# Reordering the start-up weight loads and moving the sample preparation into the last FFN group of a hybrid decoder step

### What is the reference?

```python
# mod = silu(c) @ w_ada + b_ada, split in shift, scale, gate for both sub-layers
h = LN0(x) * (1 + scale1) + shift1
q, k, v, zu, zv = split(h @ w_in)
A = u * (tril(W_s) @ gv + b_s)             # chunked gating, u = gelu(zu), gv = LN(gelu(zv))
B = attention(q, k, v, window=128, sinks)  # sample rows also read cache_k_win, cache_v_win
x = LN1(alpha * x + gate1 * (concat(B, A) @ w_o))
h = LN0(x) * (1 + scale2) + shift2
x = LN2(alpha * x + gate2 * ((silu(h @ w_gate) * (h @ w_up)) @ w_down))
# sample outputs also hold the caches rolled by 8 rows
```

### What was edited?

The two large loads of w_in and w_o no longer stand ahead of the adaLN slices: w_in comes behind slices 0 to 2, and w_o behind slice 5, before slices 6 to 8. SAMPLE_PREP is called from inside the last prompt group's FFN, right after step (a) of its first tile, once bank 0 has been read. The recorder class also gets a tracking of PSUM accesses that is off in these runs and adds no instruction.

```diff
-        t_win = R.dma("pool", "w_in", w_in_sb[:], w_in.rearrange("(k p) n -> p k n", p=128))
-        t_wo = R.dma("pool", "w_o", w_o_sb[:], w_o.rearrange("(k p) n -> p k n", p=128))
...
+        for cc in range(3):
+            ada_load(cc)
+        t_win = R.dma("pool", "w_in", w_in_sb[:], w_in.rearrange("(k p) n -> p k n", p=128))
         for cc in range(6):
-            ada_load(cc)
             ada_compute(cc)
+            if cc + 3 < 6:
+                ada_load(cc + 3)
+            if cc == 2:
+                t_wo = R.dma("pool", "w_o", w_o_sb[:], w_o.rearrange("(k p) n -> p k n", p=128))
         t_ada = ada["last"]
         for cc in (6, 7, 8):
             ada_load(cc)
...
-        def ffn_group(ntiles, grp, x1_toks, y_dsts, ysem, h2_toks=None):
+        def ffn_group(ntiles, grp, x1_toks, y_dsts, ysem, h2_toks=None, post_hook=None):
...
             for kind_, t_ in order:
                 {"a": stage_a, "b": stage_b, "c": stage_c}[kind_](t_)
+                if post_hook is not None and kind_ == "a" and t_ == 0:
+                    post_hook(("dve", R.cnt["dve"]))
...
-        def SAMPLE_PREP():
+        def SAMPLE_PREP(bank0_free=None):
             t_ckb = R.dma("pool", "c_ck", ckb, ck.rearrange("b j c -> j b c"), [state.get("h2T_free")])
             t_cm = R.op("dve", lambda e: e.memset(cvb, 1.0), [state.get("hidT_free")])
             for h_ in range(2):
                 t_cvb[0] = R.dma("pool", "c_cv", cvb[:, :, h_, 0:64], cv[:, :, h_ * 64:(h_ + 1) * 64].rearrange("b j d -> j b d"), [t_cm])
             R.dma("sp", "roll", outk[:, 0:120, :], ck[:, 8:128, :])
             R.dma("sp", "roll", outv[:, 0:120, :], cv[:, 8:128, :])
-            tev = [state["pZ_free"], state.get("hidT_free")]
+            tev = [state["pZ_free"], state.get("hidT_free"), bank0_free]
...
-            ffn_group(4, 0, toks, [yp[...] for t_ in range(4)], "y", h2_toks)
+            ffn_group(4, 0, toks, [yp[...] for t_ in range(4)], "y", h2_toks,
+                      post_hook=(SAMPLE_PREP if g_ == 3 else None))
         tiles[17]["x1free"] = x1g_free[0]
-        SAMPLE_PREP()
         tk = mixer_tile(tiles[17], None)
```

More of the change, by code:

```diff
@@ L1 @@
+import os
 from contextlib import ExitStack
@@ L34, in __init__ @@
         self.dsem = {}
+        self.psum_acc = {}
+        self.track = bool(os.environ.get("KCHECK"))
     def _flat(self, deps, out):
@@ L77, in replay @@
     def replay(self, eng, e):
+        n = 0
+        acc = self.psum_acc.setdefault(eng, [])
         for it in self.ops[eng]:
@@ L81, in replay @@
             elif it[0] == "op":
-                it[1](e).then_inc(self.sem[eng], 1)
+                bi = it[1](e)
+                bi.then_inc(self.sem[eng], 1)
+                n += 1
+                if self.track:
+                    banks = set()
+                    for a in list(bi.ins.ins) + list(bi.ins.outs):
+                        if getattr(a, "memref", None) == "ps":
+                            es_ = 2 if "bfloat16" in str(a.dtype) else 4
+                            row = 16384 // es_
+                            col0 = a.offset % row
+                            ext = 1 + sum((c - 1) * abs(st) for st, c in list(a.ap)[1:])
+                            for b in range((col0 * es_) // 2048, ((col0 + ext - 1) * es_) // 2048 + 1):
+                                banks.add(b)
+                    if banks:
+                        acc.append((n, banks))
@@ L83, in replay, with check_psum @@
             else:
                 e.dma_start(out=it[1], in_=it[2]).then_inc(self.dsem[it[3]][0], 16)
+    def check_psum(self):
+        engs = list(self.ops)
+        pos = {k: 0 for k in engs}
+        cnt = {k: 0 for k in engs}
+        vc = {k: {x: 0 for x in engs} for k in engs}
+        hist = {k: {0: dict(vc[k])} for k in engs}
+        dcount = {}
+        progress = True
+        while progress:
+            progress = False
+            for eng in engs:
+                while pos[eng] < len(self.ops[eng]):
+                    it = self.ops[eng][pos[eng]]
+                    if it[0] == "wait":
+                        key, val = it[1], it[2]
+                        if key in cnt:
+                            if cnt[key] < val:
+                                break
+                            src = hist[key][val]
+                        else:
+                            if dcount.get(key, 0) < val:
+                                break
+                            src = hist[key][val]
+                        for x in engs:
+                            vc[eng][x] = max(vc[eng][x], src[x])
+                    elif it[0] == "op":
+                        cnt[eng] += 1
+                        vc[eng][eng] = cnt[eng]
+                        hist[eng][cnt[eng]] = dict(vc[eng])
+                    else:
+                        key = it[3]
+                        dcount[key] = dcount.get(key, 0) + 16
+                        hist.setdefault(key, {})[dcount[key]] = dict(vc[eng])
+                    pos[eng] += 1
+                    progress = True
+        assert all(pos[k] == len(self.ops[k]) for k in engs), "deadlock in recorded program"
+        import bisect
+        nbad = 0
+        per_bank = {}
+        for eng, lst in self.psum_acc.items():
+            for idx, banks in lst:
+                for b in banks:
+                    per_bank.setdefault(b, {}).setdefault(eng, []).append(idx)
+        for b, d in per_bank.items():
+            for E, xs in d.items():
+                for F, fs in d.items():
+                    if E == F:
+                        continue
+                    for x in xs:
+                        seen = hist[E][x][F]
+                        j = bisect.bisect_right(fs, seen)
+                        if j < len(fs) and hist[F][fs[j]][E] < x:
+                            nbad += 1
+                            if nbad <= 20:
+                                print("PSUM UNORDERED bank", b, E, x, "vs", F, fs[j])
+        print("check_psum: unordered pairs =", nbad)
+        return nbad
@@ L939, in build_nc @@
             h2_toks = [fds[t_ + 1]["th"] if (t_ < 3 and fds[t_ + 1] is not None) else None for t_ in range(4)]
-            ffn_group(4, 0, toks, [yp[(g_ * 4 + t_) * 128:(g_ * 4 + t_ + 1) * 128, :] for t_ in range(4)], "y", h2_toks)
+            ffn_group(4, 0, toks, [yp[(g_ * 4 + t_) * 128:(g_ * 4 + t_ + 1) * 128, :] for t_ in range(4)], "y", h2_toks,
+                      post_hook=(SAMPLE_PREP if g_ == 3 else None))
         tiles[17]["x1free"] = x1g_free[0]
-        SAMPLE_PREP()
         tk = mixer_tile(tiles[17], None)
@@ L968, in _ @@
                 R.replay("pool", e)
+        if R.track:
+            R.check_psum()
     return nc
```

### What did one profiled run look like?

The page is one execution under the profiler, slowest core; times in us unless marked ns, Lnnn a source line. Parts: engine busy times, 40 slices in busy tenths (PEclk is TensorE's granted clock), DMA queues, the critical chain, the costliest instruction groups (busy, mean ns, idle before and its releaser), DMA issues.

```text
span 1631.9 us, 17229 instructions; the slowest of 8 cores (1602.6 to 1631.9 us)
## 1 busy us (share of the span) xinstructions
PE 1061.1 (65%) x5686; PEld 502.3 (31%) x5686; DVE 528.7 (32%) x989; ACT 501.3 (31%) x910; POOL 239.4 (15%) x223
## 2 busy tenths in 40 slices
PE   0025778279968873998688569958872999062543
PEld 0012334134423331443233234423331443031430
DVE  1012445421055554211655522045555110404000
ACT  1004535421035553110655521035553110241100
POOL 1010000012141000211600012142000211700212
PEclk9996889689988985999888879988986999575575
DMA  9993632059728000996530049827000897390995
GB/s 172 167 162 55 82 50 41 0 64 140 120 65 117 13 14 1 113 132 104 105 51 27 1 48 143 121 67 125 14 17 1 102 132 115 99 111 3 119 150 92
DMA packets 159481, 132.83 MB, mean 81 GB/s; under 512 B 11377, under 2 KB 137457, under 8 KB 159362
## 3 DMA queue, kind: packets, MB, share of 16 engines
q0 software_dynamic: 151184, 107.03, 51.4%
q1 hardware_dynamic: 8210, 24.70, 4.7%
HBM read 229.30 MB, written 11.40 MB: 147 GB/s over the span
## 4 chain that ended last, share of the span: by engine, by line
PE 41%; DMA 18%; DVE 18%; ACT 11%; issue 6%; another core or an unknown queue 3%; POOL 1%; DVEq 1%; ACTq 0%; SPq 0%; POOLq 0%
DMA ring<-w_up 8%; PE ps L821 8%; PE ps L848 7%; PE ps L826 7%; PE ps L768 6%; DMA ring<-w_down 5%; PE ps L494 4%; PE ps L548 4%; DVE st L391 2%; ACT xn L411 2%; DVE h2T L788 2%; DVE x1g L864 1%; DVE st L379 1%; DVE stP L391 1%
## 5 line engine op out<-in xcount | busy, mean ns | idle before, releaser
L821 PE MATMUL ps<-h2T,ring 128*128 128x512 bf16 (+1 forms) x880 | 194.1, 371 | 58.8 <-DMA ring<-w_up 41.5
L848 PE MATMUL ps<-ring,hidT 128*128 128x512 bf16 x748 | 173.8, 390 | 27.2 <-DMA ring<-w_down 22.4
L826 PE MATMUL ps<-h2T,ring 128*128 128x512 bf16 (+1 forms) x880 | 189.1, 363 | 0.0
L494 PE MATMUL ps<-mask_sb,ident 128*128 128x512 bf16 x802 | 186.2, 386 | 0.0
L84 POOL DMA_DIRECT2D ring<-w_gate x55 | 48.6, 884 | 903.9 <-PE ps L821 783.4
L833 DVE TENSOR_TENSOR hidT<-sg_sb,ps 128x512 bf16<-128x512 f32 (+1 forms) x110 | 66.8, 608 | 331.4 <-PE ps L826 275.1
L548 PE MATMUL ps<-w_in_sb,hT 128*128 128x512 bf16 (+1 forms) x552 | 115.7, 371 | 69.5 <-DVE tmpA L861 47.0
L831 ACT ACTIVATE sg_sb<-ps 128x512 f32<-128x512 f32 (+1 forms) x110 | 58.7, 533 | 307.6 <-PE ps L821 246.7
L821 PEld LDWEIGHTS ps<-h2T,ring 128*128 128x128 bf16 x880 | 85.6, 107 | 151.2 <-issue 76.0
L425 PE MATMUL ps<-ident,xn 128*128 128x128 bf16 x200 | 22.2, 278 | 164.3 <-ACT xn L411 164.3
L768 PE MATMUL ps<-w_o_sb,mixcatT 128*128 128x512 bf16 x272 | 96.4, 532 | 30.8 <-ACT mixcatT L763 30.8
(11 more groups left out here) (147 smaller groups left out, 1216.3 us busy)
## 6 DMA issues: line engine op xcount, KB each, us to landing
ring<-w_gate POOLq DMA_DIRECT2D x55, 512.0 KB, 10.6
ring<-w_up POOLq DMA_DIRECT2D x55, 512.0 KB, 12.9
ring<-w_down POOLq DMA_DIRECT2D x55, 512.0 KB, 6.8
ring<-w_ada POOLq DMA_DIRECT2D x12, 1024.0 KB, 17.5
xinb<-xp SPq DMA_DIRECT2D x16, 512.0 KB, 4.2
yp<-x1g SPq DMA_DIRECT2D x16, 512.0 KB, 2.7
w_in_sb<-w_in POOLq DMA_DIRECT2D x1, 3584.0 KB, 50.3
w_o_sb<-w_o POOLq DMA_DIRECT2D x1, 2048.0 KB, 61.6
```

The source lines that it names most:

```text
L494: tk_ = R.op("pe", lambda e, bk=bk: e.matmul(out=bank(bk), lhsT=ident[:], rhs=mask_sb[:, 2, :], start=True, stop=True), [t_mask, t_ident, ...
L821: R.op("pe", lambda e, k=k, j=j, bA=bA, wg=wg: e.matmul(out=bank(bA)[:, 0:N], lhsT=wg[:, k, j * 128:(j + 1) * 128], rhs=h2T[:, k, 0:N], st ...
L826: R.op("pe", lambda e, k=k, j=j, bB=bB, wu=wu: e.matmul(out=bank(bB)[:, 0:N], lhsT=wu[:, k, j * 128:(j + 1) * 128], rhs=h2T[:, k, 0:N], st ...
L848: td = R.op("pe", lambda e, f=f, j=j, t_=t_, half=half, wd=wd: e.matmul(out=bank(2 * t_ + half), lhsT=hidT[:, f, t_ * 128:(t_ + 1) * 128], ...
```

### How fast was the old version?

| what | value |
|---|---|
| median of the runs | 1641.26 us |
| the profiled execution's own time | 1633.51 us |
| its span (slowest core) | 1631.9 us |
| TensorE busy | 1061.1 us, 65% |
| VectorE, ScalarE, GpSimd busy | 528.7, 501.3, 239.4 us |
| chain of waits: PE, DMA, DVE, ACT | 41%, 18%, 18%, 11% |
| ScalarE busy from 1387 to 1415 us | 10.23 us, 21 instructions |

### Faster or slower?

The kernel now needs 2.8% less time.

The kernel after takes 1593.41 us (median of 11 runs), where the kernel before, timed beside it, takes 1639.1 us. The ratio is 0.9718, with a 95% interval of 0.9695 to 0.9742, which is 46 us less. The profiled execution has a span of 1590.6 us against 1631.9 us.

The account below looks back on a forecast made before the run. TensorE was taken to wait for transfers at the start (w_o's bytes) and after the last prompt FFN (late ck), with the sample FFN still bound by weight transfers: 1641.3 - 12 - 35 = 1594 us, range 1579 to 1609.

Parts of the forecast that it names:

- -12 us at the start: First prompt tile: w_o alone holds the GpSimd load queue about 12 us ahead of the adaLN slices; moving it saves that.
- -35 us in the tail: After the last prompt FFN: hoisted sample preparation gains 36 us, less about 1 us for the memset in VectorE's way.
- Both halves of the step: Start-up loads: w_o's transfer, about 12 us, leaves the first tile's wait; w_in only moves among bytes that all must land.
- When ck lands: Last prompt FFN: hoisted ck goes out near 1376 us, should land about 1390, with transposes done near 1400.
- ScalarE's queue: Sample projection: copies precede four normalisations of about 3.6 us each; first eviction near 1415 instead of 1448.92, gaining 34 us.
- The step from there to the head transposes: Sample tile after the first eviction: ten head transposes, which before waited for filler matmuls, gain up to 38 us.
- The 36 us taken for the head transposes: Sample tile: value taken between the eviction's 34 us gain and the head transposes' gain of up to 38 us.

### Why was the prediction right, and which of its terms were off?

The forecast was 1594 us, in a range of 1579 to 1609 us, as a sum of -12 us at the start and -35 us in the tail. The measured time is 1593.41 us against 1639.1 us before (ratio 0.9718).

In what follows the tail is the stretch from VectorE's first PSUM read after the last prompt FFN to the end, and a mean is that over the eight cores of one profiled execution.

**Main cause: the sample's cached keys (ck) no longer arrive 50 us after the last prompt FFN.** Before, ck was issued at 1414.74 us, behind GpSimd's gain and bias of four tiles, and TensorE stood idle for 51.56 us. GpSimd had itself waited for the normalised tiles, and from 1384 to 1400 us the profiled core's DMA moved 3 GB/s or less, so it was the place in the queue that held ck back for these 30 us; the other 20 us are its landing. With only the sample preparation moved, and the start-up loads in their old order, the kernel took 0.9799 of the time before, 33 us less, and the time from the first PSUM read to the transposes fell from 49.6 to 4.6 us in the mean. With only its loads moved and its transposes left behind the last prompt FFN, the tail was 20.6 us shorter than before, and with both moved 31.3 us. The forecast had -35 us for the tail. The timed runs give 33 us for the sample preparation alone, and 36 us from the kernel with the new load order alone to the full change.

**The start.** The step was that w_o's transfer alone, about 12 us, comes off the first tile's wait, and that moving w_in among bytes that must all land changes nothing. With only the order of the loads changed the kernel took 0.9938 of the time before, 10 us less, and with only w_o placed behind the slices 0.9919, 13 us less. Their intervals overlap, and the first eviction of the first prompt tile comes 11.4 us and 10.0 us earlier in the mean. Both halves of the step held. w_o was loaded in time for its first use: TensorE's first product with it was released by ScalarE's copy and not by a transfer.

```profile
161.80 4.42 PE L849 MATMUL ps<-w_o_sb,mixcatT 128*128 128x512 bf16 x10 [1.51 <-ACT mixcatT L844]
```

**When ck lands.** The forecast was an issue near 1376 us and a landing about 14 us later, behind the last slices of w_down. It landed 9.5 us after its issue at 1366.85 us, and thus ahead of the end of the last prompt FFN. Before it took 20.9 us, beside the cv, roll and weight loads. The roll copies no longer stand beside it at all: their place in SyncE's queue now comes behind the loads of the last prompt tiles, and the trace has them issued at 1207 us. The 4.78 us that TensorE still waits are those of VectorE's first read and statistics, so the transfer is wholly hidden. This also takes away a difference between the cores. Before, ck was issued 30.3 us after the first PSUM read on every core and landed 14 to 23 us later, and the tail took 234 to 251 us; after, it took 210 to 214 us.

**ScalarE's queue.** The step was that the first eviction of the sample projection waits for the copies and the four normalisations, at 3.6 us each, and so gains 34 us. The direction was right, and the size was off. The copies were done 13.8 us after the first PSUM read, where the forecast had about 15.5, and the normalisations then followed each other in 2.7 to 3.0 us, as their statistics were ready. Before, they came 3.3 to 5.7 us apart, as they waited for VectorE. The first eviction comes 26.2 us after the first PSUM read instead of 64.5 us, a gain of 38 us on the profiled cores and 36.4 us in the mean.

**The missing term.** The step from there to the head transposes, in which the gain was to grow from 34 us to 36 or even 38, failed. One half of it held: TensorE no longer works on filler matmuls when the cast is done, so the head transposes follow the cast's start in 0.9 us instead of 4.2 us. The other half took the stretch from the eviction to the cast as unchanged, and with it the rotation at its old length of 2 us. The timeline of the kernel before:

```profile
1450.67 0.24 DVE L579 TENSOR_TENSOR tmpA<-qkf,cos_sb 128x80 f32<-128x80 f32 x1 [43.74 <-ACT vf L561]
...
1452.40 0.24 DVE L584 TENSOR_TENSOR qkf<-tmpA 128x80 f32<-128x80 f32 x1
...
1455.84 0.72 ACT L588 CAST qkb<-qkf 128x640 bf16<-128x640 f32 x1
...
1460.02 0.75 PE L607 MATMUL ps<-ident,qkb 128*64 128x128 bf16 x10
```

In the kernel after the rotation takes 11 us (1405.49 to 1416.53), since the earlier sample tile meets GpSimd's output work of the last prompt tiles, and the cast begins 12.6 us after the eviction instead of 6.9 us. So the gain shrinks, from 38 to 36 us on the profiled cores (39.7 us after the first PSUM read against 75.6 us) and from 36.4 to 34.2 us in the mean. The 36 us taken for the head transposes were met as a number and not by the way it was reached. With GpSimd's gain and bias of that group left out, the rotation took 2 us, the cast came 7.0 us earlier, and the kernel took 0.9672 of the time before, 7.5 us less again. That the tail's sum came out close is luck in part: a loss that the forecast did not have was offset by a gain at ScalarE that was larger than forecast.

A wait of this form is what the Trainium skill describes: its page "SBUF — State Buffer", section "SBUF: two separate sides", says that VectorE and GpSimd share a pair of ports, and that of a VectorE instruction with two SBUF inputs and a GpSimd instruction that reads SBUF the one that starts first keeps the pair for its whole length, while the other waits. The traces agree: the slow rotation instructions have two SBUF inputs, take 2.4 us instead of 0.24 us, and end 0.1 us after the GpSimd instruction of 2.35 us beside them, which reads its two inputs from SBUF as well.

**What stays open.** Between the first tile and the last prompt FFN's end the gain drifts from 12.4 to 9.4 us in the means. The stretch from the first to the last prompt FFN has the same code in all seven profiled kernels and takes 919 to 929 us in the means, so this is within the scatter, and no cause is named. Handing the last group's gain and bias to another engine, or delaying them, was not tried. The run without them shows what is to be won, about 7 us.

### What carries over to other kernels?

Find the long idle stretch in the timeline and ask who issued the transfer that ended it, and behind what that issue stood in its engine's queue. An issue behind arithmetic on the same engine is a wait that no bandwidth removes: it was 30 of the 50 us here, and moving the loads alone won 21 of the tail's 31 us. Then look at what the earlier work will run beside: here VectorE's short instructions met GpSimd's long ones and gave 7 us back. The trace before already held such a meeting, behind an ordinary prompt group, so a forecast can look there for the price.

### What did the runs show of the hardware?

- A VectorE product of 128x80 values, 0.24 us alone, took 2.4 us beside a GpSimd product of 128x1024 values that takes 2.35 us. In the kernel before the same happens behind ordinary prompt groups; its timeline at 1100 us:

```profile
1100.46 2.36 POOL L876 TENSOR_TENSOR x1g<-x1g,lnv 128x1024 f32<-128x1024 f32 x1
...
1100.52 2.40 DVE L580 TENSOR_TENSOR tmpA<-qkf,sin_sb 128x80 f32<-128x80 f32 x1
```

- GpSimd pays as well, when VectorE starts first: in the kernel in which only the sample's loads were moved forward one of its products took 3.14 us instead of 2.35 us beside VectorE's residual instruction, a scalar_tensor_tensor of 128x1024 values, which had itself been held up and took 3.32 us instead of 1.23 us:

```profile
1389.03 2.34 POOL L958 TENSOR_TENSOR x1g<-x1g,lnv 128x1024 f32<-128x1024 f32 x1
1389.14 3.32 DVE L945 SCALAR_TENSOR_TENSOR x1g<-x1g,tmpA 128x1024 f32<-128x1024 f32 x1
...
1391.52 3.14 POOL L957 TENSOR_TENSOR x1g<-x1g,lnv 128x1024 f32<-128x1024 f32 x1
```

- The same load of ck landed 20.9 us after its issue with six weight loads, cv and the roll copies issued around it, and 9.5 us after it behind the last slices of w_down. Over the eight cores it was 14.3 to 22.9 us and 7.8 to 9.5 us.
